# One SBUF map, earlier loads, V kept on chip, compact bias tables and another group order in a hybrid encoder block

**Profile.** One profiled execution on the slowest core, in us unless ns is written; L12 is line 12 of the kernel. 1 busy time (PEld: TensorE's weight loads), 2 busy tenths in 40 slices (PEclk: granted clock), 3 DMA queues, 4 the chain that ended last, 5 costly groups with the idle time before them and its releaser, 6 DMA issues.

```text
span 2512.8 us, 43596 instructions; the slowest of 8 cores (2482.3 to 2512.8 us)
## 1 busy us (share of the span) xinstructions
PE 2070.4 (82%) x14933; PEld 1113.8 (44%) x14933; DVE 1008.7 (40%) x1520; ACT 987.9 (39%) x1691; POOL 668.7 (27%) x722
## 2 busy tenths in 40 slices
PE   5898888878769969950878499974699999999998
PEld 4753333336424435520444266643344444444443
DVE  3469886342000004770344377756422323223210
ACT  4546666661223325640556044441122322223222
POOL 3235553112111101115041233321322322232222
PEclk9999999998889979965889799995799999999999
DMA  9768787869989988939261677658286998989994
GB/s 227 238 101 114 109 113 123 119 108 126 130 142 162 164 212 161 165 74 205 63 128 35 161 221 241 219 171 174 76 235 193 158 278 141 275 156 231 215 180 78
DMA packets 202885, 403.36 MB, mean 161 GB/s; under 512 B 15792, under 2 KB 92592, under 8 KB 191024
## 3 DMA queue, kind: packets, MB, share of 16 engines
q0 software_dynamic: 95072, 176.30, 47.6%
q1 hardware_dynamic: 86480, 203.30, 27.2%
q10 hardware_dynamic: 21120, 20.97, 2.7%
HBM read 419.49 MB, written 169.87 MB: 235 GB/s over the span
## 4 chain that ended last, share of the span: by engine, by line
PE 59%; DVE 12%; DMA 8%; issue 7%; ACT 4%; SPq 4%; ACTq 3%; POOL 1%; DVEq 1%; POOLq 0%
PE ps_psA L414 10%; PE ps_psG L1649 9%; PE ps_psG L1669 9%; PE ps_psG L1655 9%; PE ps_psX L1242 4%; SPq L396 4%; DVE sb_stg L592 4%; PE ps_psA L410 4%; ACTq L1021 3%; DVE sb_t L587 2%; DMA sb_Eh<-nabias 2%; PE ps_psE L1257 2%; PE ps_sps L771 2%; DVE sb_yAT L862 1%; DMA sgT<-sb_stg 1%
## 5 line engine op out<-in xcount | busy, mean ns | idle before, releaser
L414 PE MATMUL ps_psA<-sb_hT,sb_wbf 128*128 128x512 bf16 x2304 | 527.9, 381 | 54.3 <-ACT sb_stg L528 21.2
L414 PEld LDWEIGHTS ps_psA<-sb_hT,sb_wbf 128*128 128x128 bf16 x2304 | 222.6, 98 | 322.5 <-issue 84.0
L1736 DVE TENSOR_TENSOR sb_actT<-sb_sa,ps_psG 128x512 bf16<-128x512 f32 x128 | 88.0, 688 | 486.5 <-PE ps_psG L1655 464.6
L1649 PE MATMUL ps_psG<-sb_xinT,sb_wgu 128*128 128x512 bf16 x1024 | 243.5, 381 | 1.0 <-DVE sb_xinT L1715 1.0
L1655 PE MATMUL ps_psG<-sb_xinT,sb_wgu 128*128 128x512 bf16 x1024 | 242.1, 379 | 0.0
L1669 PE MATMUL ps_psG<-sb_wdn,sb_actT 128*128 128x512 bf16 x1024 | 223.6, 379 | 1.2 <-DVE sb_actT L1736 1.2
L1694 ACT ACTIVATE sb_sa<-ps_psG 128x512 f32<-128x512 f32 x128 | 76.4, 597 | 317.5 <-PE ps_psG L1649 308.9
L410 PE MATMUL ps_psA<-sb_wbf,sb_hT 128*128 128x256 bf16 x1280 | 160.9, 289 | 45.3 <-ACT sb_vst L383 36.1
L1582 POOL DMA_INDIRECT out<-sb_yst,sb_idx_all x64 | 101.8, 1591 | 305.3 <-ACT sb_yst L1706 300.1
L410 PEld LDWEIGHTS ps_psA<-sb_wbf,sb_hT 128*128 128x128 bf16 x1280 | 131.0, 104 | 68.8 <-issue 47.8
L1029 ACT ACTIVATE sb_ptn<-ps_spn 128x930 bf16<-128x930 f32 (+8 forms) x128 | 101.2, 810 | 151.5 <-issue 79.2
(11 more groups left out here) (162 smaller groups left out, 3294.8 us busy)
## 6 DMA issues: line engine op xcount, KB each, us to landing
sb_wgu<-wcv SPq DMA_DIRECT2D x40, 1024.0 KB
sb_xt<-x SPq DMA_DIRECT2D x64, 512.0 KB, 6.7
wcv<-w_gate POOLq DMA_DIRECT2D x80, 256.0 KB, 8.9
qkT<-sb_stg SPq DMA_DIRECT2D x80, 256.0 KB, 6.6
wcv<-w_up POOLq DMA_DIRECT2D x80, 256.0 KB, 10.2
wcv<-w_down POOLq DMA_DIRECT2D x80, 256.0 KB, 9.8
sb_wdn<-wcv SPq DMA_DIRECT2D x20, 1024.0 KB, 15.8
sgT<-sb_stg SPq DMA_DIRECT2D x64, 256.0 KB, 12.9
```

The lines of the kernel that those rows point to most:

```text
L414: ins = e.matmul(ps[:], lhsT=wb_[:, c, j * 128:(j + 1) * 128], rhs=hT[:, c, tb * 512:(tb + 1) * 512], start=(c == 0), stop=(c == 7))
L1649: ins = e.matmul(pa[:], lhsT=wgu[2 * k_][:, c, fsl], rhs=xT[:, c, :], start=(c == 0), stop=(c == 7))
```

**Starting point.**

| | us |
|---|---|
| median of 3 runs | 2534.88 |
| lowest and highest | 2527.35, 2690.75 |
| the profiled execution | 2514.39 |
| its span, slowest core (core 2) | 2512.8 |
| spans of the eight cores | 2482.3 to 2512.8 |
| granted PE clock, mean of a core | 0.918 to 0.923 |

**Reference program.**

```python
h = rms_norm(x, norm1_g)                        # x: 8 sequences x 4096 tokens x 1024
qa, ka, va, qn, kn, vn, ga, gn = split(h @ w_in)   # 768 x3, 512 x3, 1024 x2 columns
qa = rotary(rms_norm(qa), pos); ka = rotary(rms_norm(ka), pos)
for g, (window, dilation) in enumerate([(128, 1), (512, 4), (2048, 16)]):   # 4 heads of 64 each
    out_g, lse_g = attention within +-64 steps of `dilation` tokens
y_a = sum_g softmax_g(lse_g) * out_g            # 256 columns
y_b = neighbourhood_attention(rms_norm(qn), rms_norm(kn), vn, rpb)   # 8 heads, 64 x 64 grid, 8 x 16 window
x = x + (sigmoid(ga) * (y_a @ P_A) + sigmoid(gn) * (y_b @ P_B)) @ w_out
h2 = rms_norm(x, norm2_g)                       # then 16 experts, each takes its best 512 tokens
x = x + expert_choice_swiglu(h2)                # 1024 x 1024 gate, up, down
```

**Modification.** All SBUF tiles get written-out addresses in one map (`at`, `ring_at`), so that tiles of later stages lie where earlier ones have ended and their loads need to wait only for those. On that:

- The small bf16 constants come straight from HBM; the f32 ones are loaded after A. The rotary tables are loaded at step 26.
- An item of dilated V takes its 128 tokens at the group's stride out of hT and its result stays in Vg, one buffer for each group. Two V items a step for token blocks 0 to 3, three for blocks 4 to 7, 16 of group 16 after the last step.
- Weight chunks are loaded in twos (512 columns), two buffers.
- psA has four banks; msps, rotps as before. The rotation matmul, the sine product and the sum of an item come three items after its projection instead of two. stg has 7 slots. Neighbourhood V's staging lies over the temporaries of q and k, so its copies wait for the last of those.
- Conversions in B go by a running sum of item lengths, one for each 3.8; in C one for every second window, in D one for every third item.
- C's order is head pair by head pair, groups 16, 4, 1 in each; one yacc and one dacc, in the order of group 16; the closing falls to group 1 and yAT is written contiguously. C's first pair is loaded after the 16th gate item; the loads of D's V and of its first two head pairs are in SP's queue between C's.
- Bias tables have 1716 columns, the mask already in them, one buffer for each of 8 heads; they are loaded by POOL in C. Items of the first and last grid rows take their bias in two pieces.
- E's weights and constants are loaded in A and D, its gates in D; its PE work starts after D's last exponential.

```diff
+K = 1024
+ARENA = 28288
+M_HT = 0
+M_V0 = 64 * K
+M_V1 = 80 * K
+M_V2 = 96 * K
+M_X = 112 * K
+M_W = 144 * K
+M_S = 160 * K
...
-        NSTG, NVST = 8, 8
+        NSTG, NVST = 7, 8
+        hT = at("hT", M_HT, [128, 8, S], BF16)
+        Vg = [at("Vg%d" % g, (M_V0, M_V1, M_V2)[g], [128, 32, 256], BF16) for g in range(3)]
+        cosT = at("cosT", M_X, [128, S], F32)
+        sinT = at("sinT", M_X + 16 * K, [128, S], F32)
+        Vn = at("Vn", M_X, [128, 32, 512], BF16)
+        wbf = ring_at("wbf", M_W, 2, [128, 8, 2 * CW], BF16)
+
...
+        sqb = ring_at("sqb", M_S, 3, [128, 512], BF16)
+        lnb = ring_at("lnb", M_S + 3 * K, 2, [128, 512], F32)
+        rstd = ring_at("rstd", M_S + 7 * K, 2, [128, 512], F32)
+        qnb = ring_at("qnb", M_S + 11 * K, 3, [128, 512], BF16)
+        t1 = ring_at("t1", M_S + 14 * K, 2, [128, 512], F32)
+        t2 = ring_at("t2", M_S + 18 * K, 2, [128, 512], F32)
+        vst = ring_at("vst", M_S, NVST, [128, 4, CW], BF16)
+        stg = ring_at("stg", M_S + 22 * K, NSTG, [128, 1024], BF16)
...
+        psA = pring(esB, "psA", 4, [128, 512], F32)
...
         for tb in range(8):
-            for ci in range(3):
-                for t in range(4 * tb, 4 * tb + 4):
-                    itemsB.append((len(itemsB), ci, 'v', t, tb))
+            todo = [(0, 4 * tb + a) for a in range(4)] + [(1, r * 8 + tb) for r in range(4)]
+            if tb >= 4:
+                todo += [(2, r * 2) for r in range(4 * (tb - 4), 4 * (tb - 4) + 4)]
+            if tb == 7:
+                todo += [(2, r * 2 + 1) for r in range(16)]
+            for (g, a) in todo:
+                itemsB.append((len(itemsB), g, 'v', a, tb))
+            block_end.append(len(itemsB))
         NB1 = len(itemsB)
...
+        def v_tokens(n):
+
+            _, ci, kd, a, b = itemsB[n]
+            nm = chunks[ci][0]
+            d = 1 if nm == 'vn' else GD[ci]
+            nblk = 32 // d
+            return lambda h: h.rearrange("p (j q r) -> p r j q", q=128, r=d)[:, a // nblk, a % nblk]
+
+        def v_place(n):
+
+            _, ci, kd, a, b = itemsB[n]
+            nm, col0, off = chunks[ci]
+            return vst[(n - VN0) // 4 % NVST][:, a % 4, :] if nm == 'vn' else Vg[ci][:, a, :]
+
...
+        def load_wpair(e, pr):
+
+            if pr >= 2:
+                e.wait_ge(b_mm, max(chunk_end[2 * pr - 4], chunk_end[2 * pr - 3]))
+            own = [ci for ci in (2 * pr, 2 * pr + 1) if ci < len(chunks)]
+            if w_one[pr]:
+                col0 = chunks[own[0]][1]
+                e.dma_start(out=wbf[pr % 2][:], in_=win_d[:, col0:col0 + 2 * CW].rearrange("(c p) n -> p c n", p=128)).then_inc(w_ld[pr % 2], 16)
+            else:
+                for ci in own:
+                    col0 = chunks[ci][1]
+                    e.dma_start(out=wchunk(ci), in_=win_d[:, col0:col0 + CW].rearrange("(c p) n -> p c n", p=128)).then_inc(w_ld[pr % 2], 16)
...
-                if s == 20:
+                if s == 26:
                     e.dma_start(out=cosT[:], in_=cos_d).then_inc(cs_ld, 16)
...
-                if NB1 <= i - 2 < NB:
-                    n, ci, kd, j, tb = itemsB[i - 2]
+                if NB1 <= i - 3 < NB:
+                    n, ci, kd, j, tb = itemsB[i - 3]
...
+        PACE = {'d': 2.3, 'n': 2.1, 'g': 1.8, 'v': 0.9}
...
-                    if n % 2 == 0:
-
+                    due += PACE[kd]
+                    if due >= 3.8:
+                        due -= 3.8
                         e.wait_ge(b_mm, n + 1)
                         convert_next(e, 1)
...
+                    if kd == 'g' and ng[n] == 16:
+                        C_begin_loads(e)
...
-        pairs = [(g, hp) for g in range(3) for hp in range(2)]
...
+        pairs = [(g, hp) for hp in range(2) for g in (2, 1, 0)]
...
+        def C_begin_loads(e):
+
+            vn_stored(e)
+            for k in range(NSTG):
+                e.wait_ge(stg_st[k], 16 * qk_st[k])
+            C_load_pair(e, 0)
+
         def C_sp(e):
-            B_done(e)
-            C_load_pair(e, 0)
-            C_load_V(e, 0)
+            e.wait_ge(b_mm, NB)
             C_load_pair(e, 1)
-            C_load_V(e, 1)
+            B_stored(e)
             C_load_pair(e, 2)
+            for m in range(4):
+                for a in range(8):
+                    e.dma_start(out=Vn[a * 16:(a + 1) * 16, :, :].rearrange("j (i m) c -> j m i c", m=4)[:, m],
+                                in_=vn_d.rearrange("(i a m j) c -> a m j i c", a=8, m=4, j=16)[a, m]).then_inc(vn_ld, 16)
             C_load_pair(e, 3)
-            e.wait_ge(c_win, 16)
-            C_load_V(e, 2)
             C_load_pair(e, 4)
             C_load_pair(e, 5)
+            e.wait_ge(c_win, 32)
+            D_load_pair(e, 0)
+            e.wait_ge(c_s, end_c[4])
+            D_load_pair(e, 1)
 
         def C_pe(e):
-            B_done(e)
-            e.wait_ge(cstb_rdy, 2)
+            e.wait_ge(mask_ld, 16)
...
+        def c_kept(buf, win):
 
             g, w = pairs[win // 8][0], win % 8
-            d = GD[g]
-            if g == 0:
+            if g == 2:
                 return buf[:, w * 512:(w + 1) * 512]
             if g == 1:
-                return buf.rearrange("p (u r) -> p r u", r=d)[:, w // 2, (w % 2) * 512:(w % 2) * 512 + 512]
-            return buf.rearrange("p (u r) -> p r u", r=d)[:, 2 * w:2 * w + 2, :]
+                u0 = (w % 2) * 128
+                return buf.rearrange("p (k r u) -> p r k u", k=4, r=4)[:, w // 2, :, u0:u0 + 128]
+            return buf.rearrange("p (r u) -> p u r", r=16)[:, 32 * w:32 * w + 32, :]
 
         def c_like(ap, win):
-            return ap.rearrange("p (r u) -> p r u", r=2) if pairs[win // 8][0] == 2 else ap
+            g = pairs[win // 8][0]
+            if g == 2:
+                return ap
+            if g == 1:
+                return ap.rearrange("p (u k) -> p k u", k=4)
+            return ap.rearrange("p (u r) -> p u r", r=16)
 
         def C_act(e):
-            B_done(e)
...
+                if w - 1 in z_of:
+                    z = z_of[w - 1]
                     g, hp = pairs[(w - 1) // 8]
+                    o = (w - 1) % 8 * 512
                     e.wait_ge(c_rd, z + 1)
                     e.wait_ge(c_y, w)
-                    e.tensor_tensor(out=c_tokens(yAT[:, hp, :], w - 1), in0=c_like(ysum[(w - 1) % 2][:], w - 1),
-                                    in1=c_like(rdC[(w - 1) % 2][:], w - 1), op=ALU.mult).then_inc(c_yT, 1)
+                    e.tensor_tensor(out=yAT[:, hp, o:o + 512], in0=ysum[z % 2][:], in1=rdC[z % 2][:], op=ALU.mult).then_inc(c_yT, 1)
...
         def C_pool(e):
-            for w in range(40):
-                e.wait_ge(c_win, w + 4)
+            for h in range(4):
+                if h == 0:
+                    B_stored(e)
+                D_load_bias(e, h)
+            for w in range(3, NWIN, 2):
+                e.wait_ge(c_win, w)
                 convert_next(e, 1)
-
-        def C_done(e):
-
...
+        def na_bias(i):
+
+            if i == 0:
+                return [(0, 4, 15), (4, 8, 7)]
+            if i == 7:
+                return [(0, 8, 0), (8, 3, 19)]
+            return [(0, 15, 0)]
...
         def D_sp(e):
-            C_done(e)
-            for hp in range(4):
-                D_load_pair(e, hp)
+            D_load_pair(e, 2)
+            e.wait_ge(c_yT, 16)
+            load_gates(e, 0)
+            e.dma_start(out=g2r[:], in_=g2_d).then_inc(g2_ld, 16)
+            D_load_pair(e, 3)
+            e.wait_ge(d_s, 96)
+            load_gates(e, 1)
 
...
         def D_pool(e):
-            C_done(e)
-            e.dma_start(out=negm[:], in_=negm_d).then_inc(nm_ld, 16)
-            for h in range(4):
-                D_load_bias(e, h)
+            e.wait_ge(c_win, NWIN)
             e.dma_start(out=PA[:], in_=wa_d.rearrange("(c p) n -> p c n", p=128)).then_inc(br_ld, 16)
             e.dma_start(out=PB[:], in_=wb_d.rearrange("(c p) n -> p c n", p=128)).then_inc(br_ld, 16)
-            e.wait_ge(nm_ld, 16)
-            for h in range(8):
-                if h >= 4:
-                    D_load_bias(e, h)
-
-                e.wait_ge(nb_ld[h % 4], 16 * (h // 4 + 1))
-                e.tensor_tensor(out=Eh[h % 4][:], in0=Eh[h % 4][:], in1=negm[:], op=ALU.add).then_inc(d_eh, 1)
-                if h >= 3:
-                    convert_next(e, 6)
+            for k in range(4, NGD, 3):
+                e.wait_ge(d_s, k)
+                convert_next(e, 1)
+                if 64 <= k < 67:
+                    for c in range(8):
+                        e.dma_start(out=WO[:, c, :], in_=wo_d[c * 128:(c + 1) * 128, :]).then_inc(wo_ld, 16)
             convert_next(e, N_CONV)
...
-                    vo = NA_VOFF[(NA_VAR[i], m)]
-                    for s_ in range(2):
-                        for hf in range(2):
-                            ps_ = slice(64 * hf, 64 * hf + 64)
-                            ins = e.matmul(sp_[ps_, s_, 0:w], lhsT=ident8[:, 64 * hf:64 * hf + 64],
```

(26 more changed lines are left out.)

643 lines of the change are left out of this document (318 added, 325 removed).

**Estimate beforehand.** Up to stage E TensorE is short of full almost everywhere, with DVE bounding dilated q, k. Savings of 317 us from 2514.4 give 2197.4; 0.8% more for the median, 2215; five 2 us handovers, 2225 us; range 2185 to 2320.

**After the run.** Run time went down by 11.7%.

The changed kernel takes 2242.66 us (median of 10 runs, 2231.6 to 2434.8) against 2535.69 for the kernel before (10 runs). Executions in which the cores of one die ran at a lower clock are left out of every comparison, here and in the experiments; the ratio of the others is **0.883, interval 0.880 to 0.886**, faster. The forecast was 2225, range 2185 to 2320. The profiled execution took 2234.85 us, its slowest core (core 6) 2233.0, the other cores 2207.0 to 2227.5, clock 0.955 to 0.966.

A forecast was written before the change was run, and what follows sets the result against it.

The forecast's parts named there:

- Rival 1: Dilated q, k: POOL drifts back beside the sum, items stay at 2.76 us, kernel 2269 us; chance 0.10.
- PE waiting for weights in B: Projections: a listed sign that the prediction is wrong, PE waiting for weights or stage buffers; no size given.
- the lower bound of 127: Stage A: its time in us if strided loads are free, against 140.5 taken.
- a weight load longer than its matmul's 109 ns becomes the pace: Stage A, dilated V: strided loads set about 0.98 us per group 4 item and 1.28 per group 16 item.
- a weight conversion goes out every second item: Neighbourhood V: conversions every 1.75 us make copies wait 42 us in ScalarE for V stores; pacing by length gives 3.7.
- no copy waiting for a V store: Neighbourhood V: a listed sign that would show the forecast right, copies no longer waiting for stores of V.
- rival 2: Projections: DMA bounds them, at 137 GB/s the stage takes 720 us, +88, kernel 2313 us; chance 0.14.
- rival 4: Stage C: loads of D's V hold SP's queue 75 us, pair 3 comes late, +38, kernel 2263 us; chance 0.05.
- rival 5: Stages B to D: TensorE's clock falls to 0.50 during work, kernel 2535 us and up; chance 0.02.
- two exponentials of 1.02 and ScalarE's logarithm and exponential: Stage C, group 1: with closing moved there, these bound a window at 3.5 us.
- Rival 3: Stage C: strided PSUM and SBUF accesses cost DVE 2.34 us each, +65, kernel 2290 us; chance 0.07.
- three waits for tables and the tail: Stage D: they make up 31 of its 192 us; 7 allowed for the tail, stage forecast -22.

The follow-up runs named there:

- experiment 2: The changed kernel with three projection banks (psA) instead of four, the sum still three items behind; ratio to the kernel before 0.905.
- experiment 4: The changed kernel with one weight conversion for every 5.0 us of items in the projections instead of 3.8; ratio to the kernel before 0.904.
- experiment 3: The changed kernel with dilated V items of groups 4 and 16 reading 128 neighbouring tokens instead of strided ones; ratio to the kernel before 0.886.
- the controls: The changed kernel itself, unedited, profiled again on two more chips; ratios to the kernel before 0.887 and 0.884.
- experiment 8: The changed kernel with stage C's first q and k loaded after the last gate instead of after the 16th; ratio to the kernel before 0.890.
- experiment 6: The changed kernel with stage D's reciprocal on VectorE replaced by a plain copy; ratio to the kernel before 0.882, D 171.2 us for 178.1.

**Why the prediction was right or wrong.**

**Dilated q, k: right in size, half right in reason.** Forecast -44, measured -50. The order of the waits did what the prediction worked out: POOL waits for the sum of two items before, the sum costs 0.69, DVE lost 0.44 us an item. The item then fell to PE's 2.16, below my 2.3. But I priced the stage by DVE alone and gave the fourth bank no part in it; without it the stage takes 240.5 (experiment 2). Rival 1 is out.

**Neighbourhood q, k: right.** Forecast -34.5, measured -32; three banks give 158 again. Some 8 us of the 129.3 are traffic, the wait for weights among them (120.9 in experiment 4), which the prediction didn't have, and PE waiting for weights in B was one of its own signs of being wrong; without it the four banks would have given more than I asked of them.

**Stage A: wrong term.** Forecast -4, measured -14 (on the slowest cores 144.5 to 127.3 us, the lower bound of 127, which stood for free strided loads). The step that failed is "a weight load longer than its matmul's 109 ns becomes the pace". The loads did lengthen, to a median of 143 ns, near the 154 that I carried over, and hid all the same (experiment 3). I asked whether the load is longer, not whether anyone waits for it. The Trainium skill (SBUF — State Buffer, "Door 1: The DMA port swizzle") has strided reads free while two accesses fall in one 16-byte line. Tokens 16 apart are past that, and the record of the load is longer, 143 ns for 98, but no time was lost, there or at 4 apart. What the 14 us came from (fewer items in the early steps, the tables' later load, the lighter start) no run here parts.

**Neighbourhood V and gates: mis-sized.** Forecast -54.5, measured -35. Of the 20 us some 10 are the core on which I read it (336 us; the median core had 326.5). The other 10 are 291.8 us for the 281.5 of the forecast; with less traffic it is 275.1 (experiment 4). The step that failed is "a weight conversion goes out every second item" as the whole cause of the store waits, and "no copy waiting for a V store" with it: paced by length they lasted (32 and 29 us), because the same bytes now fall into projections that are some 110 us shorter, and the DMA share rose to 1.1. That is rival 2, at 142 to 160 GB/s instead of 137. It took 24 to 32 us of the projections (experiment 4), not 88.

**Start of C to D: mis-sized, -112.5 for -129** by the prediction's own cut. Here the core is no excuse: the median core had 291.5 us before, the one I read 291. The handovers took 2.5 and 5.5 us where I had 1 and 1.5. On no core does PE wait for a DMA in C or D, so rival 4 is out. C took 168.6 us (175 in the controls) for 157. Some 8 of the 12 lie in the first two pairs, group 16 and group 4 of the first two heads: 29.2 and 28.4 us at the median, where the same work took 26.2 and 24.4 in the second two heads, near the forecast. There the clock was 0.55 to 1.00, which is rival 5 in small, but it isn't all: on core 7, at 1.00 throughout, they took 26.7 and 27.0, with 4 us of PE stops for which the profile names no releaser. Some 2 to 4 are the closing windows at 3.81 instead of 3.5: "two exponentials of 1.02 and ScalarE's logarithm and exponential" is what I bounded them by, and not the round trip of the two banks. Rival 3 is out by the rows of C above. The Trainium skill (the same page and section) calls non-contiguous PSUM patterns significantly slower for matmuls. VectorE's read at 16-byte steps was not slower, 0.692 us, and no run here shows a matmul with such a pattern. That PE no longer stands idle before C and D is read from the trace; only the gap before C was also put to a test (experiment 8).

**Stage D: half the size.** Forecast -22, measured -10.5 by the prediction's own cut. The -20.4 of the table would look right only because it holds the wait ahead of the third item, which the prediction had counted above. The term that failed is the 31 of the 192 us, "three waits for tables and the tail". Half of it was the closing of blocks at the ends of pairs, which the change leaves in place: 5.6 us at three ends (experiment 6). On the slowest cores, 192 to 186 us, this shows plainly.

**Before E: right**, -28 for -29. **The sum:** 282 us at the median core against 317. A and the dilated items gave 16 more; V with the gates gave 20 less, half of it the choice of core, the start of C to D 17 less and D 11 less. That 2225 lies only 18 us below 2243 is in part luck: the profiled execution had been forecast at 2197.4 and took 2234.9, and the 0.8% and the 10 us added for what no row shows covered most of the difference.

**What to carry to other kernels.**

When a stall has two covers, a moved step and a further buffer, take both away in thought one at a time: here each alone gave 16 and 0 us, together 50. Read a term on the median core, not on the slowest, some of whose long windows are its own alone, and measure it between the same two instructions that the forecast used: D looked right by one cut and is half by the other. And when compute gets shorter and the bytes don't, look at the DMA share of the new stages first: here it was 0.95 to 1.12 in the projections, and four ways of moving background transfers to another stage only moved the wait.
